# Query and key norms: one row of head sums per column tile, and inverses spread to all partitions through memory

**Profiler page.** How to read it: one execution, slowest core, us unless ns; L and a number is a source line. 1 busy time by engine, 2 the same in 40 slices (tenths; PEclk the granted TensorE clock), 3 DMA queues, 4 the chain that set the end, 5 groups by cost and what they waited for, 6 DMA issues and landing times.

```text
span 1408.7 us, 15657 instructions
## 1 busy us (share of the span) xinstructions
PE 1343.0 (95%) x6635; PEld 689.5 (49%) x6635; DVE 380.7 (27%) x533; ACT 220.0 (16%) x392; POOL 17.3 (1%) x33
## 2 busy tenths in 40 slices
PE   6999999999988999999998999999999999999978
PEld 5787788788863333333333333333333333333337
DVE  4069714221342122222221212112122121212233
ACT  1312046223010101101011010110101101011011
POOL 0000111000000000000000000000000000000000
PEclk9999999999998999999999999999999999999999
DMA  9779994778996999999999999999999999999960
GB/s 387 303 256 402 321 384 173 254 288 325 397 378 254 381 427 429 427 427 429 427 429 428 429 428 428 429 427 429 427 429 427 429 428 426 428 426 428 426 267 31
DMA packets 50133, 530.56 MB, mean 377 GB/s; under 512 B 6029, under 2 KB 6173, under 8 KB 21221
## 3 DMA queue, kind: packets, MB, share of 16 engines
q1 hardware_dynamic: 34944, 470.67, 80.2%
q10 hardware_dynamic: 13717, 54.43, 10.5%
q0 software_dynamic: 1424, 4.76, 1.4%
HBM read 525.08 MB, written 58.38 MB: 414 GB/s over the span
## 4 chain that ended last, share of the span: by engine, by line
PE 72%; DMA 21%; DVE 4%; ACT 2%; issue 1%; SPq 0%; POOL 0%; DVEq 0%
PE PS L828 34%; DMA cst<-in_b_gu 18%; PE PS L566 12%; PE PS L874 5%; PE PS L749 3%; PE PS L843 3%; PE PS L853 3%; PE PS L994 2%; PE PS L772 2%; PE PS L834 2%; DMA ring<-in_vt 2%; DVE ring L1294 1%; PE PS L579 1%; PE PS L644 1%; ACT Zb L1187 1%
## 5 line engine op out<-in xcount | busy, mean ns | idle before, releaser
L828 PE MATMUL PS<-ring,Zb 128*64 128x512 f32 x2304 | 515.1, 600 | 0.8 <-ACT Zb L1191 0.8
L828 PEld LDWEIGHTS PS<-ring,Zb 128*64 128x64 f32 x2304 | 162.1, 138 | 314.9 <-issue 314.7
L566 PE MATMUL PS<-HL,ring 128*128 128x264 f32 x1024 | 234.2, 389 | 0.0
L566 PEld LDWEIGHTS PS<-HL,ring 128*128 128x128 f32 x1024 | 194.5, 191 | 33.2 <-issue 0.4
L1535 DVE COPY attT<-PS 64x512 f32<-64x512 f32 x32 | 21.9, 684 | 360.9 <-PE PS L828 360.9
L828 PE MATMUL PS<-Zb 128*64 128x512 f32 x384 | 91.4, 619 | 0.4 <-issue 0.4
L1195 ACT ACTIVATE Zb<-Zb 128x512 f32<-128x512 f32 x32 | 20.2, 630 | 450.5 <-DVE Zb L1513 450.5
L828 PE MATMUL PS<-HL,Zb 128*64 128x512 f32 x384 | 86.9, 594 | 0.0
L1503 DVE TENSOR_TENSOR xc<-xc,PS 128x528 f32<-128x528 f32 x68 | 47.6, 701 | 101.4 <-PE PS L874 92.5
L1187 ACT ACTIVATE Zb<-PS 128x512 f32<-128x512 f32 x32 | 19.1, 598 | 336.0 <-PE PS L857 336.0
L874 PE MATMUL PS<-Zb,attT 128*128 128x264 f32 x240 | 69.5, 412 | 0.0
(11 more groups left out here) (230 smaller groups left out, 907.2 us busy)
## 6 DMA issues: line engine op xcount, KB each, us to landing
ring<-in_wexp SPq DMA_DIRECT2D x144, 2048.0 KB, 27.8
Zb<-in_wexp SPq DMA_DIRECT2D x24, 2048.0 KB, 27.4
HL<-in_wexp SPq DMA_DIRECT2D x24, 2048.0 KB, 28.3
ring<-in_win SPq DMA_DIRECT2D x17, 2048.0 KB, 11.9
out_kvs<-in_cache ACTq DMA_DIRECT2D x8, 4032.0 KB, 33.0
out_kvs<-in_cache ACTq DMA_DIRECT2D x8, 1984.0 KB, 20.6
ring<-in_kt SPq DMA_DIRECT2D x2, 2048.0 KB, 13.4
ring<-in_vt SPq DMA_DIRECT2D x2, 2048.0 KB, 14.9
```

Of the source, the lines that this page charges most:

```text
L566: last = mm(PS[:, z_bank(n), 0:T], w[:, k, t * P:(t + 1) * P], hT[:, k, :], start=(k == 0), stop=(k == KT - 1))
L828: last = mm(PS[CAP * h:CAP * (h + 1), bank, :], src[:, k, f:f + CAP], w[:, k, h * CH:(h + 1) * CH], start=(not seeded and slot % 2 == 0 an ...
```

**Timings so far.**

| what | before |
|---|---|
| median of 3 runs | 1406.9 us (1406.82 to 1409.28) |
| profiled execution, its own time | 1410.48 us |
| span of the profiled execution | 1408.7 us |
| TensorE matmul busy | 1343.0 us (95%) |
| VectorE busy | 380.7 us (27%) |
| ScalarE busy | 220.0 us (16%) |
| DMA, mean over the span | 377 GB/s |
| reciprocals of L1294, two of 128x3168 | 39.9 us |

**Reference program.**

```python
def rmsnorm(x, g):
    xf = x.astype(jnp.float32)
    y = xf * lax.rsqrt(jnp.mean(xf * xf, axis=-1, keepdims=True) + EPS)
    return (y * g.astype(jnp.float32)).astype(x.dtype)

z = h @ lw['w_in']
xr, gr, q, k, v, g_lru, g_att = jnp.split(z, np.cumsum(IN_SIZES)[:-1].tolist(), axis=-1)
...
q = partial_rope(rmsnorm(q.reshape(B, T, N_HEADS, HEAD_DIM), lw['g_q']), pos)
k = partial_rope(rmsnorm(k.reshape(B, T, N_HEADS, HEAD_DIM), lw['g_k']), pos)
```

**Patch.** The sums of a head go to a 32-row column tile of PSUM: a matmul with 32 columns of ones for each head, four heads side by side on the four column tiles, three rounds, in three banks. One root of 128x792 then holds all 12 heads (row group r, part c is head 3r+c), and one reciprocal of 128x792 follows. GpSimd's queue writes one row of each of the four groups to memory (4x792 values), waits for that, and reads the 3168 values back to all 128 partitions, into the place where the full reciprocal stood before. The scaling and the rotation are as before.

```diff
--- before.py
+++ after.py
@@ -88,6 +88,9 @@
         self.qkn_mm = sem("qkn_mm")
         self.qkn_ev = sem("qkn_ev")
         self.qk_normed = sem("qk_normed")
+        self.qk_inv = sem("qk_inv")
+        self.inv_out = sem("inv_out")
+        self.inv_in = sem("inv_in")
         self.rot_in = sem("rot_in")
         self.roped = sem("roped")
 
@@ -268,6 +271,7 @@
 
         W2 = ring[:, 4:6, :].rearrange("p a n -> p (a n)")
         sq_qk = [W2[:, 12 * T * m:12 * T * (m + 1)] for m in range(2)]
+        inv = W2[:, 24 * T:27 * T]
         rot = [W2[0:32, 12 * T * m:12 * T * (m + 1)].rearrange("p (n t) -> p n t", t=T) for m in range(2)]
         vtok = W2[:, 0:3072].rearrange("p (b n) -> p b n", b=2)
         sS = W2[:, 3072:4608].rearrange("p (b n) -> p b n", b=2)
@@ -586,12 +590,14 @@
             def qk_sums(m):
 
                 pe.wait_ge(S.sq_qk, 12 * (m + 1))
-                for c in range(7):
-                    i = 7 * m + c
-                    n = min(CH, 12 * T - c * CH)
-                    if i >= 3:
-                        pe.wait_ge(S.qkn_ev, i - 2)
-                    mm(PS[:, 4 + i % 3, 0:n], ones, sq_qk[m][:, c * CH:c * CH + n], start=True, stop=True).then_inc(S.qkn_mm, 1)
+                if m:
+                    pe.wait_ge(S.qkn_ev, 1)
+                for c in range(3):
+                    for r in range(4):
+                        h = 3 * r + c
+                        last = mm(PS[32 * r:32 * r + 32, 4 + c, 0:T], ones[:, 0:32], sq_qk[m][:, h * T:(h + 1) * T],
+                                  start=True, stop=True)
+                last.then_inc(S.qkn_mm, 1)
 
             def stream_scores(g):
 
@@ -1034,12 +1040,10 @@
                 shift(act, 1, b)
 
             def qk_roots(m):
-                for c in range(7):
-                    i = 7 * m + c
-                    n = min(CH, 12 * T - c * CH)
-                    act.wait_ge(S.qkn_mm, i + 1)
-                    A(sq_qk[m][:, c * CH:c * CH + n], PS[:, 4 + i % 3, 0:n], ACT.Sqrt, bias=eps, scale=1.0 / HD)\
-                        .then_inc(S.qkn_ev, 1)
+                act.wait_ge(S.qkn_mm, m + 1)
+                if m:
+                    act.wait_ge(S.inv_out, 16)
+                A(inv.rearrange("p (c t) -> p c t", t=T), PS[:, 4:7, 0:T], ACT.Sqrt, bias=eps, scale=1.0 / HD).then_inc(S.qkn_ev, 1)
 
             def rows_out(kv):
                 for b, (t0, nt) in enumerate(BLK):
@@ -1289,9 +1293,10 @@
             def normed(m):
 
                 zz = Zb[:, m * 12 * T:(m + 1) * 12 * T]
-                v.wait_ge(S.qkn_ev, 7 * (m + 1))
+                v.wait_ge(S.qkn_ev, m + 1)
+                nc.vector.reciprocal(inv, inv).then_inc(S.qk_inv, 1)
                 v.wait_ge(S.rope_in, 32)
-                link(nc.vector.reciprocal(sq_qk[m], sq_qk[m]))
+                v.wait_ge(S.inv_in, 16 * (m + 1))
                 STT(zz, zz, gqk[:, m:m + 1], sq_qk[m], ALU.mult, ALU.mult).then_inc(S.qk_normed, 1)
                 v.wait_ge(S.qk_normed, m + 1)
                 v.wait_ge(S.rot_in, 32 * (m + 1))
@@ -1590,6 +1595,10 @@
             nc.gpsimd.memset(qd, 0.0).then_inc(S.diag_zero, 1)
 
             for m in range(2):
+                po.wait_ge(S.qk_inv, m + 1)
+                po.dma_start(a["heads"][m], inv[0:P:32, :]).then_inc(S.inv_out, 16)
+                po.wait_ge(S.inv_out, 16 * (m + 1))
+                po.dma_start(sq_qk[m], a["heads"][m].rearrange("(o r) n -> o (r n)", o=1).to_broadcast([P, 12 * T])).then_inc(S.inv_in, 16)
                 po.wait_ge(S.qk_normed, m + 1)
                 po.dma_start(rot[m][0:16, :, :], Z[16:32, 12 * m:12 * m + 12, :]).then_inc(S.rot_in, 16)
                 po.dma_start(rot[m][16:32, :, :], Z[0:16, 12 * m:12 * m + 12, :]).then_inc(S.rot_in, 16)
@@ -1718,6 +1727,7 @@
     for g in range(NG):
         n = SKEYS[g]
         a[f"kt{g}"] = a[f"kt{g}"].rearrange("p (s k) -> p s k", k=n)
+    a["heads"] = nc.dram_tensor("heads", (2, 4, 3 * T), F32).ap()
     build(nc, a)
```

**Outcome.** The kernel now needs 0.6% more time.

The changed kernel took 1416.04 us, median of 7 runs, against 1407.87 us for the kernel before beside it: a ratio of 1.006, with a 95% interval of 1.0035 to 1.0085. It is slower, by about 8 us. The profiled execution took 1424.96 us (span 1423.2 us) and was the longest of the seven, so the waits that it shows are probably larger than in a usual run.

What follows compares the result with a forecast made beforehand. TensorE's own time and the two chains set the pace: 8 us saved, plus up to 2 us of wait, less 1 to 2 us for late queries and 2 to 3 us contention, gives 5 to 6 us: 1401.5 us, range 1397.5 to 1407.

Steps and rivals of the forecast that it cites:

- The sums: On TensorE, 24 instructions of 264 columns take about 1.5 us instead of 5.51 us, saving 4.0 us twice, 8 us.
- The reciprocal: In the chains of queries and keys, a quarter of the columns takes about 5.0 us instead of 19.95 us.
- The keys' pair of transfers: In the keys' chain, with full queues, both dependent transfers take 16 to 17 us, no gain over the reciprocal itself.
- The queries' pair: In the queries' chain, with empty queues, both transfers take 11 to 12 us; the queries come 6 to 7 us earlier.
- Contention with the key streams: Beside the keys' transfers, the key stream load comes later by 2 to 3 us.
- The other side: Slower, chance 0.13: both new transfers need over 20 us each time, TensorE waits for queries and keys, 1411 us.

**Why the prediction was wrong.**

The main cause of the slower time: the two transfers through memory (the inverses written out, then read back to all partitions) take longer under load than the reciprocal that they replace. The keys' chain had no slack, as TensorE already waited 2.0 us at its end, and in the profiled execution it grew by 15.6 us from the queries' last copy to the product that TensorE waits for (117.30 to 161.46 us became 113.89 to 173.67 us). Of that, 8.0 us are the pair of transfers less what the shorter reciprocal saves, and 8.9 us are the rows for the rotation, which came later too; 1.2 us less idle time before the reciprocal goes against it. Without the transfers, each inverse taken where it stood (so that heads got inverses of other heads), the kernel took 1399.4 us (ratio to the kernel before 0.995, 0.9934 to 0.9966) against a ratio of 1.006 with them.

- **The sums: right.** The prediction put 24 products on four column tiles at 1.5 us instead of 5.51 us, 8 us of TensorE's time for both. They took 1.54 us, and the run without transfers gained 7 us. The Trainium skill's page "TensorEngine Tiling (Array Packing)", section "Performance Considerations", gives fourfold column tiling for a stationary side of 32 columns. The trace comes near that, at 3.5 times: a pass over 264 columns took 64 ns on average (1.54 us over 24), against 222 ns for a pass of the projection (3.56 us over 16).
- **The reciprocal: right.** 5.0 us were forecast for 792 columns, 5.10 us measured, against 19.95 us for 3168.
- **The keys' pair of transfers: the step that failed.** The prediction sized it at 16 to 17 us with full queues and called that no gain over the reciprocal, so it put the keys' chain 1 to 2 us longer at most. It held VectorE for 22.9 us, 7.4 us for 12.4 KB to memory and 14.8 us for the 1.6 MB back, and for 21.2 us in a second profile with the same pair (that of the run with the convolution's three stores held back). Against 14.9 us saved on the reciprocal this alone lengthens the chain by 6 to 8 us. The estimate took one 2 MB load's 12.4 us as the whole price of the large transfer, which left some 4 us for the small one. No row of the kernel before showed a small transfer of this kind in 3 us; the two measured took 4.9 and 7.4 us.
- **The queries' pair: mis-sized too.** 11 to 12 us were forecast because the queues were empty there before; 15.6 us were measured. TensorE's faster sums moved the next weight load and cache copy up from 77.1 to 73.2 us, 0.4 us behind the first transfer. But the empty spot was too short in any case: the second transfer, issued at 78.0 us, would have met that load at its old time as well. TensorE waited 4.1 us for the queries. The mild loss is paid by the gain: with the queries alone changed the kernel took 1403.1 us, ratio 0.9978.
- **What the sum left out.** The rows for the keys' rotation held VectorE for 17.5 us instead of 8.7 us. They took 11.8 us in the second profile, where those stores were held back behind them, and 12.9 us without the transfers, so how much of this the transfers cause is not shown. And TensorE came back from its 14.2 us wait at a granted clock of 0.50, the 1.2 GHz level: 64 instructions took 17.5 us. Before, behind a wait of 2.0 us, they took 16.2 us, so this term is 1.3 us, and 1.6 us more behind the wait for the queries.
- **Contention with the key streams: the size came out, the cause is not shown.** 2 to 3 us were forecast, and TensorE's wait for these streams grew from 0.8 to 2.8 us. But without the transfers it waited 3.2 us for them all the same, so the agreement may be luck.
- **The other side.** The prediction named the way it came, pairs of over 20 us, and put 1411 us and a chance of 0.13 on it. The keys' pair alone was over 20 us, and the kernel took 1416 us.

Is it latency or bytes? Both, about half each by the times. With a quarter of the bytes read back the kernel took 1407.0 us (ratio 0.9998), though the pair still held VectorE for 16.2 us. With both transfers made, to 96 of the 128 partitions, but nothing waiting for them it took 1409.8 us (1.003): the third key stream beside them needed 24.6 us, against 13.8 us without the transfers, and TensorE waited 13.8 us there instead of 3.0 us. With the convolution's three small stores moved off that stream as well it took 1407.7 us (0.9993), still some 6 us (0.9993 - 0.995 = 0.4%) above the kernel without transfers. So taking the transfers off VectorE's chain does not free their price in this crowded stretch.

What stays open: the rotated rows took 17.5 us in the longest execution of the changed kernel, and how much of that a usual one has was not measured; holding the stores back gave a ratio of 1.0048 (1.0033 to 1.0062), which overlaps 1.0035 to 1.0085. The split in halves rests on ratios whose intervals are 0.3 to 0.5% wide. With a quarter of the bytes the executions ran from 1401.2 to 1413.7 us, and in the profiled one of them, at 1405.3 us, the product that waits for the keys started only 0.5 us later than without the transfers (156.60 against 156.07 us); so where a usual one loses the other half is not shown.

**What to carry to other kernels.**

A reciprocal repeated on all partitions looks like waste, but here, where the queues were full, a trip through memory to spread a quarter of it cost more than the 15 us saved: price such a trip at its measured time under load, both transfers one behind the other, and add what its bytes take from the loads beside it. Before shortening work on the engine that sets the pace, ask which loads that moves up, and whether they land on the new transfer. The 0.5% that the short sums and the short reciprocal gave without the transfers is not to be had as it stands, as heads then get inverses of other heads: it bounds what a cheaper way to spread the inverses could bring, and none was tried. With every head scaled by its own inverse, the change for the queries alone gained 0.2% (0.9963 to 0.9992).

**What the runs showed of the hardware that was not expected.**

The time to landing hardly follows the size under load: 12.4 KB took 7.4 us and 1584 KB 14.8 us beside weight loads and cache copies in the changed kernel, and 396 KB took 9.6 us when the size of the second was cut to a quarter. The Trainium skill's page "DMA: Bandwidth & Descriptors", section "Anatomy of one DMA — SWDGE (gpsimd) path", fits one transfer at 2.0 us plus its bytes at 436 GB/s; by that the pair would take an estimated 7.8 us. The trace differs, with 15.6 us for the queries and 22.9 us for the keys, and the measurement decides. The same page of the Trainium skill, section "Queues, rings and completion order", says that each DMA engine takes turns between its queues, a packet at a time. A pair that shares the engines with two busy queues fits that, but no run here had the queues to itself.

A short wait of TensorE already cost clock, and a wait seven times as long cost less than twice as much. The 64 instructions behind the product that waits for the keys took 14.5 us without a wait (no transfers) or behind 0.7 us of it (the queries alone changed), 16.2 us behind 2.0 us (the kernel before, granted clock 0.61 in the first 4 us), 16.6 us behind 8.4 us (the stores held back) and 17.5 us behind 14.2 us (the changed kernel, granted clock 0.50).
